# Expert tiles of a PEER mixer loaded in the order in which their places in the ring come free

## The chip, the cores and the metric

The kernel runs on one core of a Trainium2 chip. The metric is the device time in microseconds (us) of one execution. A core has a tensor engine (PE; PEld is its weight load), a vector engine (DVE), a scalar engine (ACT), GpSimd (POOL) and a sync engine (SP), which here does nothing but wait for semaphores and issue DMA loads and stores, one after the other in program order.

## The reference, cut to what matters

Two trunk layers of a diffusion backbone are computed for 128 context tokens and 256 latent tokens with 1024 channels. Each layer ends in a PEER mixer: eight heads pick 16 of 16384 single-neuron experts for each token, by product keys. This is where the change lies:

```
ue = eu[eidx]                                  # rows of expert_u, (P, 8, 16, 1024)
ve = ev[eidx]                                  # rows of expert_v
act = jax.nn.gelu(jnp.einsum('phkd,pd->phk', ue, xb), approximate=False)
return jnp.einsum('phk,phkd->pd', gate * act, ve)
```

The kernel computes this for the latent tokens densely, over all 128 x 128 experts: a "u" tile (128 experts by 1024 channels, 512 KB) gives 128 activations for each token, gates that are zero for experts not chosen are multiplied on, and a "v" tile of the same size turns the gated activations into channels. For the 128 context tokens the chosen rows are gathered instead, 256 gathers in each layer, with 128 rows of 4 KB in one gather.

## The kernel before, in words

In each layer the mixer streams 272 tiles through a ring of four places in on-chip memory (`RING = 4`): 16 tiles of the query projection, 128 u tiles and 128 v tiles. Tile e lies in place e mod 4, so tile e may be loaded once tile e-4 has left its place. The tiles have one of three kinds (`KIND`, line 151 and before):

- P (the first 64): ACT copies the tile, rounded, out of the ring (`round_tile`, line 776), and POOL subtracts to get the rest (line 704). Both parts go to one of four "split" buffers, from which PE reads them. The place is free when the rest is done.
- D: the same, with DVE making the rest (`rest`, line 2015). The place is free when this rest is done. ACT may round tile e only after PE has finished tile e-4, whose split buffer it takes. So a D tile leaves its place long before PE uses it.
- N, the unsplit tile: PE reads it in the ring itself (lines 1433 and 1504). Its place is free only when PE has finished with it.

After tile 63 five stages follow (`PHASES`), each a loop of bodies of four tiles. In this text k0 to k3 are the four steps of a body. Tiles 64 to 79 are 4 bodies of u tiles, all N. Tiles 80 to 143 and 144 to 207 are 16 bodies each of v, u, v, u, of kinds D, D, N, D. Tiles 208 to 239 and 240 to 271 are 8 bodies each of v tiles, again D, D, N, D. So in all stages from tile 80 on the unsplit tile is that of step k2.

Every engine runs its part in program order. SP issues one load after the other: `experts` (line 642) calls `load` for tile 0, 1, 2, ... 271, and `load` waits for the place (`tile_free`, lines 621 to 627) and issues (line 619). ACT, for each tile: after PE has finished tile e, round tile e+4 (if it is landed), then GELU for a u tile; also copies of the coefficients (lines 973, 981). DVE, for each step: one-hot tables for the gates of a coming group (`hots`, lines 1986 to 1996) and the gating of a group (`gate`, line 2008) in the steps k1 and k3 of the stages of tiles 80 to 207 and in every step of tiles 208 to 239; then `rest(e + 4)` if that tile is of kind D; then the rest of the coefficients (line 2025); then one or two gathered rows (`take_row`, lines 2034 and 2041; 1, 1, 2, 1 rows in the four steps). POOL issues the gathers (line 714), at most five ahead of DVE. PE: the token product with one-hot tables (line 1487), then the tile's product (lines 1425 for u, 1495 for v, 1504 for an unsplit v). PE's token product waits for the tables and gates that DVE makes in a step before.

Of the kernel before, what the change touches and what calls it, by code (L numbers as in the profile page):

```python
# [42 lines left out]
RING = 4  # L43
# [3 lines left out]
JQ = NK // QT  # L47
TL = T_LAT
GRP = TL // JQ
SEQ_TILES = 16 + NK * 2  # L50
# [66 lines left out]
def dense(n):  # L117

    return n + 1 - (SEQ_TILES if n >= POS["pw1"] else 0)
# [4 lines left out]
START = [("q", j) for j in range(16)] + [("u", j) for j in range(U_START)]  # L124
# [21 lines left out]
KIND = "P" * N_START + "".join(p.kind * p.bodies for p in PHASES)  # L146
# [8 lines left out]
def upto(kinds, e):  # L155

    return sum(KIND[:e + 1].count(k) for k in kinds)


def split_v(p):  # L160
# [108 lines left out]
def build_trunk(nc, x_t, small_d, mixer_d, w_tiles, e_u, e_v, u_rows, v_rows, y_t, s_new):  # L269
    ctx = ExitStack()  # L270
    with ctx:
# [60 lines left out]
        def sm(name, a=0, b=None):  # L332
            buf, at = (small, SM) if name in SM else (smallm, MX)
            o, n = at[name]
            return buf[:, o + a:o + (n if b is None else b)]
# [241 lines left out]
        def head_tile(i):  # L577

            if i < 4:
                return smallm[:, i * D:(i + 1) * D]  # L580
            if i < 7:
                return h_sb[:, (i - 4) * D:(i - 3) * D]
            if i == 7:
                return ar(3072 + 2 * T, D)
            return ar(ZP + A_CH * (TS + 2) + (i - 8) * D, D)
# [26 lines left out]
        @block.sync  # L612
        def _(sp):
            def put(n, src, free, count):

                if free is not None:
                    sp.wait_ge(free, count)
                sl = n % RING
                sp.dma_start(ring[:, sl * D:(sl + 1) * D], src).then_inc(w_land[sl], 16)

            def tile_free(l, e):

                if KIND[e] == "P":
                    return lo_pool, RESTS["P"] * l + upto("P", e)
                if KIND[e] == "D":
                    return lo_dve, RESTS["D"] * l + upto("D", e)
                return tile_used, SEQ_TILES * l + e + 1 + SPLIT

            def load(n, src):
                m = n - RING  # L630
                if m < 0:
                    put(n, src, None, 0)
                elif m < N_DENSE0:
                    put(n, src, dense_used, dense(m))
                elif m < POS["pw1"]:
                    put(n, src, *tile_free(0, m - N_DENSE0))
                elif m < POS["peer1"]:
                    put(n, src, dense_used, dense(m))
                else:
                    put(n, src, *tile_free(1, m - POS["peer1"]))  # L640

            def experts(l, wq):

                base = POS["peer%d" % l]
                for k, (kind, j) in enumerate(START):
                    load(base + k, w_tiles[wq + j] if kind == "q" else e_u[l, j])
                for stage in PHASES:
                    u, v = stage.u0, 0
                    for e in range(stage.first, stage.first + 4 * stage.bodies):
                        if stage.what[e % 4] == "u":  # L650
                            load(base + e, e_u[l, stage.uq * JQ + u])
                            u += 1
                        else:
                            load(base + e, e_v[l, stage.vq * JQ + v])
                            v += 1

            sp.dma_start(small[:, :], small_d).then_inc(s_small, 16)
            xd = x_t.rearrange("(c p) t -> p c t", p=P)
            for c in (0, 4):
                sp.dma_start(x3[:, c:c + 4], xd[:, c:c + 4]).then_inc(s_x, 16)  # L660
            for i in range(HEAD_T):
                sp.dma_start(head_tile(i), w_tiles[i]).then_inc(head_land[i // 2], 16)
            half = NMIXER // 2
            for n in range(N_DENSE0):
                load(n, w_tiles[HEAD_T + n])

                if n == POS["in"] + 4:
                    sp.dma_start(smallm[:, 0:half], mixer_d[:, 0:half]).then_inc(s_mixer, 16)
                if n == POS["in"] + 6:
                    sp.dma_start(smallm[:, half:], mixer_d[:, half:]).then_inc(s_mixer, 16)  # L670

            sp.wait_ge(rw_evV, RW_EV[RW_AT[(1, "S", 1)]][1])
            for d in range(2):
                sp.dma_start(s_new[d].rearrange("q p i -> p q i"), sm("s0", d * 256, (d + 1) * 256)
                             .rearrange("p (q i) -> p q i", i=HEAD)).then_inc(s_out, 16)
            experts(0, T_Q0)
            for n in range(POS["pw1"], POS["peer1"]):
                load(n, w_tiles[n - POS["pw1"] + T_PW1])
            experts(1, T_Q1)
            for c in range(0, DC, 2):  # L680
                sp.wait_ge(y_ready, c + 2)
                sp.dma_start(y_t.rearrange("(c p) t -> p c t", p=P)[:, c:c + 2], ph[:, c:c + 2]).then_inc(s_out, 16)
            sp.wait_ge(s_out, 16 * (2 + DC // 2))
# [3 lines left out]
        def _(pool):  # L687
# [8 lines left out]
            def rests(l):  # L696
# [3 lines left out]
                def rest(e):  # L700

                    r, p_ = (n0 + e) % RING, (e0 + e) % SPLIT
                    pool.wait_ge(hi_ready, ROUNDS * l + upto("PD", e))
                    pool.tensor_tensor(split[:, (2 * p_ + 1) * D:(2 * p_ + 2) * D], ring[:, r * D:(r + 1) * D],  # L704
                                       split[:, 2 * p_ * D:(2 * p_ + 1) * D].bitcast(F32), ALU.subtract)\
                        .then_inc(lo_pool, 1)
# [1539 lines left out]
```

## Time and profile before

| | us |
|---|---|
| median of 3 runs | 2995.14 (2994.09 to 2998.56) |
| the profiled execution, its own time | 2993.03 |
| span of its instructions | 2991.2 |

| engine | busy us (share of the span) |
|---|---|
| PE | 2586.3 (86%) |
| PEld | 2028.4 (68%) |
| DVE | 2202.6 (74%) |
| ACT | 873.0 (29%) |
| POOL | 1098.6 (37%) |

The core moved 641.96 MB, 215 GB/s in the mean. The profile is of one execution. A row of idle time names who ended it ("<- DMA ring<-in_e_u": a load of a u tile landed). All times are counted from the start of the span.

### The profile page before, as it was taken

How to read it: one execution, taken by the hardware profiler on the slowest of the kernel's cores; microseconds unless marked ns; L12 is line 12 of the kernel's file. 1: busy time of each engine (PE TensorE's matmuls, PEld its weight loads, DVE VectorE, ACT ScalarE, POOL GpSimd, SP SyncE). 2: the span in 40 equal slices, each digit the busy share in tenths (PEclk: the TensorE clock that was granted, in tenths of full speed). 3: DMA queues.
4: the chain of work that ended last, by engine and by line, in shares of the span. 5: the costliest groups of instructions: out<-in, count | busy, mean ns of one | idle time of the engine just before them, and what ended most of it. 6: DMA issues, size and time to landing. Idle time of an engine off the chain costs nothing.

```text
span 2991.2 us, 55108 instructions
## 1 busy us (share of the span) xinstructions
PE 2586.3 (86%) x21740; PEld 2028.4 (68%) x21740; DVE 2202.6 (74%) x4401; ACT 873.0 (29%) x1447; POOL 1098.6 (37%) x699
## 2 busy tenths in 40 slices
PE   6978888999969988887779898899869989996787
PEld 5937686699856766665457554899747767774465
DVE  2625264489968987887778793699959988897877
ACT  3322221344202222222223322545012222222233
POOL 4400000469614443443225000579424444442233
PEclk8958889999989999998989899999979999998998
DMA  6341311335657887886559224345748888885577
GB/s 252 121 162 65 132 42 58 124 127 181 223 174 275 324 318 292 322 320 247 211 187 397 90 92 141 109 153 177 255 154 324 329 300 318 320 323 210 187 277 273
DMA packets 177596, 641.96 MB, mean 215 GB/s; under 512 B 20512, under 2 KB 22560, under 8 KB 177184
## 3 DMA queue, kind: packets, MB, share of 16 engines
q1 hardware_dynamic: 103712, 371.41, 34.9%
q0 software_dynamic: 73728, 268.47, 25.0%
q8 instruction: 99, 1.62, 0.2%
q14 instruction: 57, 0.47, 0.0%
HBM read 637.96 MB, written 1.84 MB: 214 GB/s over the span
## 4 chain that ended last, share of the span: by engine, by line
PE 58%; DVE 20%; DMA 12%; issue 4%; ACT 4%; POOL 1%; SPq 1%; ACTq 0%; DVEq 0%; POOLq 0%
PE banks L1425 19%; PE banks L1495 10%; DMA ring<-in_e_u 8%; PE banks L1504 6%; PE banks L1108 5%; PE banks L1366 4%; DVE rows L2034 4%; PE banks L1180 3%; DVE split L2015 3%; DVE picks L2041 3%; ACT split L776 3%; DVE hot_i L1986 3%; DVE hot_g L1996 2%; PE banks L1487 2%; DMA ring<-in_w_tiles 2%
## 5 line engine op out<-in xcount | busy, mean ns | idle before, releaser
L1425 PE MATMUL banks<-h_parts,split 128*128 128x256 f32 (+1 forms) x6144 | 831.0, 294 | 11.1 <-POOL h_parts L721 9.7
L1425 PEld LDWEIGHTS banks<-h_parts,split 128*128 128x128 f32 x6144 | 793.5, 193 | 15.4 <-issue 9.1
L776 ACT ACTIVATE split<-ring 128x1024 fp32r<-128x1024 f32 x416 | 437.8, 1053 | 723.2 <-DMA ring<-in_e_u 517.8
L704 POOL TENSOR_TENSOR split<-ring,split 128x1024 fp32r<-128x1024 f32 x128 | 342.4, 2693 | 702.4 <-ACT split L776 701.8
L2015 DVE TENSOR_TENSOR split<-ring,split 128x1024 fp32r<-128x1024 f32 x288 | 351.4, 1220 | 285.5 <-ACT split L776 285.2
L714 POOL DMA_INDIRECT rows<-in_e_v,row_at x256 | 339.0, 1324 | 551.6 <-DVE picks L2041 507.5
L1495 PE MATMUL banks<-split,coef_parts 128*128 128x512 f32 x1920 | 509.3, 420 | 27.8 <-DVE coef_parts L2025 27.8
L714 POOL DMA_INDIRECT rows<-in_u_rows,row_at x256 | 331.9, 1296 | 515.0 <-DVE dots L2034 483.0
L1495 PEld LDWEIGHTS banks<-split,coef_parts 128*128 128x128 f32 x1920 | 379.7, 203 | 117.3 <-DVE coef_parts L2025 31.9
L1487 PEld LDWEIGHTS banks<-hot_g,hot_i 128*128 128x128 f16 x4096 | 123.4, 97 | 338.9 <-DVE hot_g L1996 297.2
L1504 PE MATMUL banks<-ring,coef_whole 128*128 128x512 f32 x768 | 349.7, 598 | 0.0
L1487 PE MATMUL banks<-hot_g,hot_i 128*128 128x32 f16 x4096 | 144.3, 178 | 229.1 <-DVE gated L2008 226.7
L2041 DVE SCALAR_TENSOR_TENSOR picks<-rows,row_gate,picks 128x1024 f32<-128x1024 f32 x252 | 315.7, 1277 | 5.1 <-DMA rows<-in_e_v,row_at 5.1
L2034 DVE CUSTOM_DVE_ANT_0 rows<-rows,h_ctx 128x1024 f32<-128x1024 f32 x256 | 304.4, 1217 | 0.0
L1504 PEld LDWEIGHTS banks<-ring,coef_whole 128*128 128x128 f32 x768 | 141.0, 191 | 141.3 <-issue 140.0
L1986 DVE TENSOR_TENSOR hot_i<-iota_h,routes_t 128x1024 f16<-128x1024 f16 x256 | 175.4, 685 | 7.1 <-PE banks L1487 7.0
L1108 PE MATMUL banks<-h_sb,ring 128*128 128x384 f32 x416 | 141.5, 500 | 2.2 <-ACT h_sb L816 2.2
L973 ACT ACTIVATE coef_parts<-gated 128x256 fp32r (+1 forms) x160 | 65.0, 411 | 264.8 <-PE banks L1495 253.4
L1996 DVE TENSOR_TENSOR hot_g<-hot_j,gate_t 128x256 f16<-128x256 f16 x512 | 126.3, 288 | 8.7
L1433 PE MATMUL banks<-h_plain,ring 128*128 128x256 f32 x512 | 128.2, 407 | 0.0
L1108 PEld LDWEIGHTS banks<-h_sb,ring 128*128 128x128 f32 x416 | 81.4, 196 | 59.6 <-issue 5.3
L1433 PEld LDWEIGHTS banks<-h_plain,ring 128*128 128x128 f32 x512 | 101.7, 204 | 14.4
(281 smaller groups left out, 2765.4 us busy)
## 6 DMA issues: line engine op xcount, KB each, us to landing
ring<-in_e_u SPq DMA_DIRECT2D x256, 512.0 KB, 7.0
ring<-in_e_v SPq DMA_DIRECT2D x256, 512.0 KB, 7.3
ring<-in_w_tiles SPq DMA_DIRECT2D x167, 512.0 KB, 4.5
arena<-in_w_tiles SPq DMA_DIRECT2D x9, 512.0 KB, 16.5
rows<-in_u_rows,row_at POOLq DMA_INDIRECT x256, 6.9
rows<-in_e_v,row_at POOLq DMA_INDIRECT x256, 7.1
smallm<-in_w_tiles SPq DMA_DIRECT2D x4, 512.0 KB, 9.0
x_sb<-in_x_t SPq DMA_DIRECT2D x2, 768.0 KB, 6.7
```

The source lines that it names most:

```text
L704: pool.tensor_tensor(split[:, (2 * p_ + 1) * D:(2 * p_ + 2) * D], ring[:, r * D:(r + 1) * D], split[:, 2 * p_ * D:(2 * p_ + 1) * D].bitcas ...
L714: pool.indirect_dma_start(row_slot(n), None, table, bass.IndirectOffsetOnAxis(ap=row_at[:, s:s + 1], axis=0))\
L776: act.activation(split[:, 2 * p_ * D:(2 * p_ + 1) * D], ring[:, r * D:(r + 1) * D], ACT.Copy)\
L1108: mm = pe.matmul(out, wt(n, c), rhs[c], start=(c == 0), stop=(c == DC - 1))
L1425: mm = pe.matmul(out, part(e, x, c * P, (c + 1) * P), hp4[:, y, c, t0:], start=(c == 0 and x == 0 and y == 0), stop=(c == DC - 1 and x == 1))
L1487: mm = pe.matmul(bank[(7, 4)[s % 2]][:, x * JQ:(x + 1) * JQ], oh_i[:, s % 2, x, :], oh_g[:, s % 2, x, y, :], start=(y == 0), stop=(y == 1))
L1495: mm = pe.matmul(bank[2 * b + hf][:, :], cp4[:, sl, x, b * P:(b + 1) * P], part(e, y, hf * 512, (hf + 1) * 512), start=False, stop=True, s ...
L1504: mm = pe.matmul(bank[2 * b + hf][:, :], coef_whole[:, sl * TL + b * P:sl * TL + (b + 1) * P], ring[:, r + hf * 512:r + (hf + 1) * 512], s ...
L1986: dve.tensor_tensor(pairs(oh_i[:, s]), pairs(iota_h[:, :].unsqueeze(1).to_broadcast([P, GRP, P])), routeT[:, 0, t].unsqueeze(2).to_broadca ...
L2015: dve.tensor_tensor(split[:, (2 * p_ + 1) * D:(2 * p_ + 2) * D], ring[:, r * D:(r + 1) * D], split[:, 2 * p_ * D:(2 * p_ + 1) * D].bitcast ...
L2034: dve.tensor_tensor_reduce(row_, row_, h_ctx[:, :], 1.0, 0.0, ALU.mult, ALU.add, dots[:, s:s + 1]).then_inc(row_used, 1)
L2041: dve.scalar_tensor_tensor(row_sum[:, s % 2], row_, row_gate[:, s:s + 1], row_sum[:, s % 2], ALU.mult, ALU.add).then_inc(row_used, 1)
```

## The change

SP's loads of the 272 tiles are no longer issued in the order 0, 1, 2, ... The tiles' sources are first collected in a list, and the loads are then issued in `LOAD_ORDER`, which sorts the tiles by an assumed time at which the tile four before leaves its place: e + 1 for an N tile, e - 2.5 for any other. Place, semaphore, wait and size of each single load stay, and so does the order of the loads within one place.

```
+def place_free(e):
+    return e + 1 if e >= 0 and KIND[e] == "N" else e - 2.5
+
+LOAD_ORDER = sorted(range(SEQ_TILES), key=lambda e: place_free(e - RING))
 ...
             def experts(l, wq):
                 base = POS["peer%d" % l]
-                for k, (kind, j) in enumerate(START):
-                    load(base + k, w_tiles[wq + j] if kind == "q" else e_u[l, j])
+                tiles = [w_tiles[wq + j] if kind == "q" else e_u[l, j] for kind, j in START]
                 for stage in PHASES:
                     u, v = stage.u0, 0
                     for e in range(stage.first, stage.first + 4 * stage.bodies):
                         if stage.what[e % 4] == "u":
-                            load(base + e, e_u[l, stage.uq * JQ + u])
+                            tiles.append(e_u[l, stage.uq * JQ + u])
                             u += 1
                         else:
-                            load(base + e, e_v[l, stage.vq * JQ + v])
+                            tiles.append(e_v[l, stage.vq * JQ + v])
                             v += 1
+                for e in LOAD_ORDER:
+                    load(base + e, tiles[e])
```

Worked out, the order is 0 to 80 as before, then 84, 81, 85, 82, 83, then 87, 88, 89, 86, then 91, 92, 93, 90, and so on in fours to 267, 268, 269, 266, and 271, 270 at the end. So the load of the unsplit tile 86 (step k2) stands behind those of 87 (k3) and of 88 and 89 (k0 and k1 of the body after).

## Rows read from the trace of the kernel before

**Rows 1.** Stretches of 15 bodies: window, length, busy by engine; tiles 80 to 207, both layers.

```profile
core 0: us, PE busy (x) PEld busy (x) DVE busy (x) ACT busy (x) POOL busy (x), PEclk, DMA share, GB/s
908.09:1126.33 218.24, 199.07 (x1503) 153.66 (x1502) 192.65 (x356) 65.14 (x104) 99.01 (x74) 0.99 0.87 318
1151.03:1368.23 217.20, 197.91 (x1502) 152.33 (x1501) 194.86 (x307) 65.03 (x104) 100.97 (x74) 1.00 0.87 321
...
2225.74:2441.03 215.29, 199.06 (x1503) 153.90 (x1501) 192.38 (x356) 65.30 (x104) 98.75 (x74) 0.99 0.88 323
2465.58:2684.76 219.18, 200.29 (x1503) 155.41 (x1502) 195.95 (x308) 65.32 (x104) 100.87 (x75) 0.98 0.87 319
```

**Rows 2.** Chain that ended last, one piece in tiles 80 to 143: start, us, what.

```profile
1100.47 8.06 DMA ring<-in_e_u
```

**Rows 3.** Waits of DVE in the first four stretches: us in total, times, longest.

```profile
DVE split L2015 <- ACT split L776: 23.5, 16, 2.7
...
DVE split L2015 <- ACT split L776: 20.3, 14, 2.4
...
DVE split L2015 <- ACT split L776: 20.8, 14, 3.0
...
DVE split L2015 <- ACT split L776: 21.0, 14, 2.4
```

**Rows 4.** SP's loads in one body of tiles 144 to 207: start, us, instruction.

```profile
1283.49 0.33 SPq L619 DMA_DIRECT2D ring<-in_e_v  x1
1283.87 0.43 SPq L619 DMA_DIRECT2D ring<-in_e_u  x1
...
1285.78 0.33 SPq L619 DMA_DIRECT2D ring<-in_e_u  x1
```

**Rows 5.** ACT in that body (idle time before in brackets).

```profile
1291.38 1.06 ACT L776 ACTIVATE split<-ring 128x1024 fp32r<-128x1024 f32 x1 [7.35 <-DMA ring<-in_e_u]
```

**Rows 6.** DVE in that body.

```profile
1280.07 1.22 DVE L2015 TENSOR_TENSOR split<-ring,split 128x1024 fp32r<-128x1024 f32 x1
...
1284.55 1.21 DVE L2015 TENSOR_TENSOR split<-ring,split 128x1024 fp32r<-128x1024 f32 x1
...
1292.47 1.23 DVE L2015 TENSOR_TENSOR split<-ring,split 128x1024 fp32r<-128x1024 f32 x1 [1.34 <-ACT split L776]
...
1294.81 1.22 DVE L2015 TENSOR_TENSOR split<-ring,split 128x1024 fp32r<-128x1024 f32 x1
```

**Rows 7.** PE in that body.

```profile
1284.76 0.56 PE L1487 MATMUL banks<-hot_g,hot_i 128*128 128x32 f16 x16 [1.29 <-DVE gated L2008]
1285.17 3.12 PE L1425 MATMUL banks<-h_parts,split 128*128 128x256 f32 x24
...
1294.63 1.88 PE L1504 MATMUL banks<-ring,coef_whole 128*128 128x512 f32 x4
```

**Rows 8.** Two bodies: one in which PE waited for nothing, the one shown.

```profile
1222.61:1235.51 12.90, 12.90 (x102) 10.22 (x101) 10.46 (x17) 4.33 (x7) 5.71 (x5) 1.00 0.93 321
...
1279.87:1294.63 14.76, 13.24 (x102) 10.14 (x101) 13.29 (x20) 4.33 (x7) 6.77 (x5) 1.00 0.87 325
```

**Rows 9.** Landing of the ring's loads with a record, tiles 147 to 203, then 244 to 263.

```profile
DMA to landing us min/median/max: 5.9/7.8/11.0
...
DMA to landing us min/median/max: 5.8/7.1/8.9
```

**Rows 10.** DVE between the stages, before tile 144.

```profile
1139.30 1.22 DVE L2015 TENSOR_TENSOR split<-ring,split 128x1024 fp32r<-128x1024 f32 x1 [1.96 <-ACT split L776]
```

**Rows 11.** Into tile 80: the rest of tile 80 on DVE, SP's load of tile 81.

```profile
857.62 1.23 DVE L2015 TENSOR_TENSOR split<-ring,split 128x1024 fp32r<-128x1024 f32 x1 [7.27 <-ACT split L776]
...
868.73 0.33 SPq L619 DMA_DIRECT2D ring<-in_e_u  x1
```

**Rows 12.** A body of tiles 208 to 239, a body of tiles 240 to 271.

```profile
1459.93:1480.51 20.58, 15.35 (x114) 10.52 (x111) 16.27 (x30) 4.51 (x8) 4.37 (x4) 0.92 0.58 204
...
1586.55:1598.21 11.66, 11.66 (x46) 8.28 (x45) 10.02 (x12) 4.62 (x7) 6.92 (x6) 1.00 1.02 403
```

## The prediction

> **What bounds the kernel now.** I read the page first: PE is busy for 86% of the span, DVE for 74%, so neither is the bound everywhere, and the answer must come stage by stage. The change moves loads of tiles from 80 on; before tile 80 the order is as it was. So I took the two stages of 16 bodies (tiles 80 to 207) by windows from the start of the unsplit tile in the first body to its start in the last, 15 bodies each, in both layers [rows 1]. Their lengths add up to 218.24 + 217.20 + 215.29 + 219.18 = 869.91 us for 60 bodies, 14.50 us a body. PE needs 12.90 us for a body in which it waits for nothing [rows 8], so 1.60 us a body are lost.
>
> The chain of waits names what is lost: it runs through loads of u tiles, one in every second body, each in the manner of the one of 8.06 us [rows 2]. The waits of PE alone would have pointed at DVE. One body shows the mechanism. PE ends the unsplit tile (step k2) at 1283.47. Only then SP, which stood at the load that takes this tile's place, issues it (1283.49), and right behind it those of k3 and k0 of the next body; k1's comes at 1285.78, when its place is free [rows 4]. ACT has idled 7.35 us when k3's tile lands, and rounds it at 1291.38 [rows 5], though PE had finished the tile whose buffer it takes at 1285.17 + 3.12 = 1288.29 [rows 7]. DVE, which has come to that tile's rest in its program, waits 1.34 us for ACT [rows 6]. Behind this rest stand the one-hot tables and gates without which PE may not go on: PE waits for them 1.29 us [rows 7]. In the four stretches DVE waits only for this, 23.5 + 20.3 + 20.8 + 21.0 = 85.6 us [rows 3].
>
> **What the change does, part by part.** (1) *k3's load goes ahead of the unsplit tile's.* The place that k3's next tile takes is free when DVE has made the rest of the tile before in that place, which in this body ends at 1292.47 + 1.23 = 1293.70 [rows 6]; the unsplit tile ends at 1294.63 + 3.60, about 1298.2 [rows 7]. The load thus goes out 4.5 us earlier. It was 3.1 us late against PE (1291.38 against 1288.29), so ACT will no longer wait for it but for PE, and will have rounded at about 1289.4. DVE comes to the rest at 1292.47 - 1.34 = 1291.13, so its wait goes wholly.
>
> (2) *k0's and k1's loads.* k0's goes out 2 us earlier, when its rest is made (1294.81 + 1.22 = 1296.03 against 1298.6); k1's place is the last to come free (1285.76, its load 1285.78 [rows 4, 6]), after the unsplit tile has ended, so its time does not move. Both were not what DVE waited for in this body: worth nothing by themselves.
>
> (3) *The unsplit tile's load goes behind k1's.* Now it is issued at 1283.49, then at about 1285.78 + 0.4 = 1286.2, 2.7 us later. PE comes to this tile 1294.63 - 1284.76 = 9.87 us after it began the token product of k3 [rows 7], and that start is set by DVE and moves with it. The load has 1294.6 - 1286.2 = 8.4 us. The landings on record in this stretch are those of k3 (with one load ahead of it) and k1; they took 5.9 to 11.0 us, median 7.8 [rows 9]. The unsplit tile will have one load just ahead of it, as k3's has now (8.06 us [rows 2]), and less of a burst: four loads in 2.3 us become two pairs of spread ones. So I take 7.8 us, 0.6 us before it is needed, and cost (3) at nothing. If the cover goes, the bounds are 5.9 us (nothing) and 11.0 us (2.6 us late).
>
> **The new period.** With its wait gone DVE is next. From one rest of k0 to the next it took 1294.81 - 1280.07 = 14.74 us, of which it waited 1.34: 13.40 us [rows 6]. Over the four stretches it is (869.91 - 85.6) / 60 = 13.07 us a body, since DVE enters a stage ahead of PE and uses that up. PE's floor is 12.90 us. Ends: 12.90 (everything hidden, saving 95.9 us in all 60 bodies) and 13.40 (saving 65.9). I take 13.25, nearer to the row of a body than to the mean, because not every body's wait will vanish to the last tenth: 60 x (14.50 - 13.25) = 75 us.
>
> (4) *Between the stages.* At the last body of each of the two stages DVE waits in the same way before it can make the last gate, 1.96 us before tile 144 [rows 10]. PE stands idle meanwhile. Twice in a layer, two layers: 4 x 1.9 = 7.6 us saved, between 0 and 4 x 3 (the longest such wait in the stretches is 3.0 [rows 3]).
>
> (5) *Into tile 80.* Here 84 stands ahead of 81, and 85 ahead of 82. 84's place is free when the rest of tile 80 is made, 857.62 + 1.23 = 858.85; 81 went out at 868.73 [rows 11] and so is not held back: 9.9 us of cover. What is gained is that 84 and 85 land long before they can be rounded. Nothing either way; if the cover were gone, each held load would cost a few us, once in a layer.
>
> (6) *Tiles 208 to 239.* A body takes 20.58 us at 204 GB/s with PE busy for 15.35 [rows 12]; in the chain it goes PE, ACT's round, DVE's rest and gates, PE, without a load. Nothing, at most 1 us in the first body.
>
> (7) *Tiles 240 to 271.* PE is busy for the whole 11.66 us, with the DMA engines at a share of 1.02 and 403 GB/s [rows 12]. There is nothing to gain, but something to lose: PE comes back to an unsplit tile 11.66 - 3.60 = 8.06 us after it has ended one, and the loads on record took 5.8 to 8.9, median 7.1 [rows 9]. The later issue is the risk; earlier k loads make k1's rest earlier and so move the gate in front of the unsplit tile's load away. I take nothing; the worst is 0.84 us a body (8.9 - 8.06) for 30 bodies, 25 us.
>
> **A ceiling of the memory.** The body above moved 14.76 us x 325 GB/s = 4.80 MB [rows 8]; at 13.25 us that is 362 GB/s, under the 403 GB/s that rows 12 show for a body of the last stage. The Trainium skill, page "DMA: Bandwidth & Descriptors", section "Specifications", gives about 358 GB/s of HBM for one core. By it, no body could be under 4.80 MB / 358 GB/s = 13.4 us (an estimate from that page), the saving in the bodies would be 66 us, and the queues would be full with latencies to match. The 403 GB/s in the row disagree, so I do not use it. The same page, section "Queues, rings and completion order", says that a load's semaphore write lands only after all earlier writes of that DMA engine, across its queues; by that rule the unsplit tile would now wait for three later tiles' bytes. It speaks against this change; no row here separates the two.
>
> **The sum.** 2993.03 (the profiled execution, 1.8 us over its span) - 75 - 7.6 = 2910.4. The median of the runs is 2.1 us above the profiled one: 2912.5 us, forecast 2912.
>
> **Rivals.**
> *B, the unsplit tile lands somewhat late.* PE then lags DVE. DVE tolerates a lag of about 0.9 us before its rests of k0 wait; beyond a landing of 9.3 us each us goes into the body: 13.25 + (L - 9.3). For it: medians of 7.8 leave 0.6 us only, and the rate rises by a tenth. Against: the burst is broken up. At L = 10 us the body takes 13.95: 60 x 0.55 = 33 us saved, 7.6 more between the stages, and half of the worst of (7), 12 us, lost: 2995.1 - 29, about 2966.
> *C, nothing.* The wait is taken over by another late thing (a gathered row, a rest of k0), DVE still idles 1.4 us a body: 2995. Against: rows 3 name no other wait.
> *D, slower: the unsplit tile's load is the new late one.* Its place is the only one that comes free after PE, and its load now starts last. The turning point is a landing of 9.3 + 1.25 = 10.55 us, above which a body takes more than 14.50. At the 11.0 us of rows 9: 60 x 0.45 = 27 us, and 25 us in the last stage: 2995.1 + 52 = 3047. Against: one load in the whole record took 11.0.
>
> **Chances.** A, the forecast, 0.76, with its own range from 2895 (12.90 a body and 4 us between the stages: 2995.1 - 95.9 - 4) to 2930 (13.40 a body gives 2995.1 - 65.9 - 7.6 = 2921.6, and some 8 us may be lost in the last stage). B 0.13 (2930 to 2985), C 0.05, D 0.06. The range of 8 in 10 reaches from A's low end into B: 2895 to 2955. 0.2% is 6 us, about what a measurement of this kernel can tell from no change. Faster: A and nearly all of B, 0.88. Same: C, 0.05. Slower: D and the tail of C, 0.07.
>
> **What would show it.** In the profile after: SP's loads of a body no longer in a group behind the unsplit tile's product but one by one behind DVE's rests, the unsplit tile's last; ACT's idle time before its rounds put down to PE instead of loads; DVE's wait for ACT in the four stretches under 15 us in place of 85.6; bodies of 12.9 to 13.4 us; a DMA rate of about 360 GB/s there. Wrong would be: PE idle at line 1504 until a load lands (B or D), a new wait of DVE for gathered rows (C), bodies of tiles 240 to 271 above 11.66 us (part 7), a longer way from tile 79 to tile 80 (part 5).

## The result, and the profile after

The changed kernel takes 2877.55 us (median of 4 runs, 2873.30 to 2882.46), the kernel before beside it 2994.61. The ratio is 0.9618, with a 95% interval of 0.9597 to 0.9640: 117 us less. I had forecast 2912, 83 us less, with a range from 2895 to 2955. The direction and the mechanism in the bodies held; of a saving of 117 us the forecast lacked 34, and the time lies below the range. Executions of a kernel now and then fall into a slower state, with a lower granted clock in the records than the others: one of the four runs of late_rests_old_order (3267.7 us) did, and it is left out of the numbers below.

The page of the changed kernel, its parts on busy time and on the chain that ended last (by engine, then by line; ten lines of code came in, so line 1504 is now 1514 and 2015 is 2025):

```profile
PE 2562.9 (89%) x21740; PEld 2016.4 (70%) x21740; DVE 2201.5 (77%) x4401; ACT 877.7 (31%) x1447; POOL 1121.0 (39%) x699
...
PE 55%; DVE 32%; issue 4%; DMA 3%; ACT 3%; POOL 1%; SPq 1%; ACTq 0%; DVEq 0%
```

The second of these lines was, on the page of the kernel before,

```profile
PE 58%; DVE 20%; DMA 12%; issue 4%; ACT 4%; POOL 1%; SPq 1%; ACTq 0%; DVEq 0%; POOLq 0%
```

DMA in the chain goes from 12% to 3%, DVE from 20% to 32%. DVE's busy time is the same (2202.6 before); what has gone is time in which everything waited for a load, and the chain now runs through DVE's work instead.

The four stretches of 15 bodies, by the same windows as in [rows 1]: the last two columns are the share of the DMA engines and GB/s.

```profile
core 0: us, PE busy (x) PEld busy (x) DVE busy (x) ACT busy (x) POOL busy (x), PEclk, DMA share, GB/s
910.28:1106.21 195.93, 195.49 (x1503) 153.00 (x1502) 193.79 (x359) 66.44 (x104) 103.61 (x75) 1.00 0.96 354
1126.36:1323.97 197.61, 195.64 (x1502) 152.66 (x1501) 195.47 (x308) 66.43 (x104) 103.84 (x75) 1.00 0.95 351
2165.97:2361.77 195.80, 195.45 (x1503) 153.07 (x1502) 193.65 (x359) 66.47 (x104) 102.59 (x75) 1.00 0.96 353
2382.17:2579.66 197.49, 195.53 (x1502) 152.68 (x1501) 195.34 (x308) 66.45 (x104) 102.64 (x75) 1.00 0.96 352
sum 786.83, PE 782.11 PEld 611.41 DVE 778.25 ACT 265.79 POOL 412.68; mean PE 195.53 PEld 152.85 DVE 194.56 ACT 66.45 POOL 103.17
```

60 bodies take 786.83 us, 13.11 each, where they took 14.50. PE and DVE are both busy for 99% of it. In all four stretches DVE has no wait left that the view of waits would list (85.6 us before [rows 3]). ACT's longest wait in the second stretch, before and after:

```profile
ACT split L776 <- DMA ring<-in_e_u: 105.3, 24, 8.0
```

```profile
ACT split L786 <- PE banks L1435: 77.4, 30, 3.0
```

ACT now waits for PE, which frees its buffers, and no longer for loads [rows 5]. One body shows it. SP's loads, in the order k3, k0, k1 and the unsplit tile, then k3 and k0 of the next body:

```profile
1214.86 0.33 SPq L628 DMA_DIRECT2D ring<-in_e_u  x1
1217.19 0.33 SPq L628 DMA_DIRECT2D ring<-in_e_v  x1
1221.67 0.33 SPq L628 DMA_DIRECT2D ring<-in_e_u  x1
1222.04 0.43 SPq L628 DMA_DIRECT2D ring<-in_e_v  x1
1228.23 0.33 SPq L628 DMA_DIRECT2D ring<-in_e_u  x1
1230.56 0.33 SPq L628 DMA_DIRECT2D ring<-in_e_v  x1
```

ACT, DVE and PE in that body:

```profile
1224.29 1.06 ACT L786 ACTIVATE split<-ring 128x1024 fp32r<-128x1024 f32 x1 [2.98 <-PE banks L1435]
```

```profile
1220.42 1.21 DVE L2025 TENSOR_TENSOR split<-ring,split 128x1024 fp32r<-128x1024 f32 x1
...
1226.93 1.27 DVE L2025 TENSOR_TENSOR split<-ring,split 128x1024 fp32r<-128x1024 f32 x1
```

```profile
1217.15 3.60 PE L1514 MATMUL banks<-ring,coef_whole 128*128 128x512 f32 x8
1220.64 0.56 PE L1497 MATMUL banks<-hot_g,hot_i 128*128 128x32 f16 x16
...
1230.51 1.88 PE L1514 MATMUL banks<-ring,coef_whole 128*128 128x512 f32 x4
```

The unsplit tile ends at 1217.15 + 3.60 = 1220.75; its place is loaded again at 1222.04, 1.3 us later, behind k1's load, which goes out when DVE has made k1's rest (1220.42 + 1.21 = 1221.63). Until PE needs it (1230.51) there are 8.5 us. I had put this at 8.4. DVE makes k3's rest at 1226.93 without a wait.

The loads land sooner than the 5.9, 7.8 and 11.0 us and the 5.8, 7.1 and 8.9 us of [rows 9]. The view has no landing of an unsplit tile in either trace; in the one before it has those of k1 and k3 alone, in the one after those of k0, k1 and k3. The same view (minimum, median, maximum), in tiles 144 to 203 and in the last stage:

```profile
DMA to landing us min/median/max: 4.6/6.1/7.1
DMA to landing us min/median/max: 4.5/5.5/6.9
```

Where the time went, from the starts of PE's products in the two traces (us, both layers together):

| stretch | before | after | saved | predicted |
|---|---|---|---|---|
| up to the first product of the first mixer (nothing changed) | 562.0 | 566.4 | -4.4 | 0 |
| tile 64 to the unsplit tile 82 | 245.3 | 241.8 | 3.5 | 0 |
| 60 bodies of tiles 80 to 207 | 869.9 | 786.8 | 83.1 | 75 |
| unsplit tile 142 to 146 | 49.3 | 40.6 | 8.7 | 3.8 |
| unsplit tile 206 to 210 | 54.5 | 48.4 | 6.1 | 3.8 |
| seven bodies each of tiles 208 to 239 | 290.7 | 282.2 | 8.5 | 0 |
| unsplit tile 242 to unsplit tile 270 | 164.1 | 163.7 | 0.5 | 0 |
| from tile 271 to the next layer's products, or to the end | 51.9 | 41.5 | 10.5 | 0 |

The rows add up to 116.4; all that has no row, from the first product to tile 64 and the dense part between the layers for the most part, took 0.2 more, and the spans differ by 2991.2 - 2875.1 = 116.1. The first row shows how far a single execution can be trusted: nothing differs there, and yet over all 13 traces of this study tile 64 begins between 774.9 and 789.7 us. So 15.3 of the 34 us missed are in the bodies and between the stages, whose terms were sized too small, and 19.0 are at two places at which I had expected nothing.

### The profile page after: what moved, and what is told of

The parts are those of the page before. It is cut to its first block, busy times and chain, and to the rows that moved or that the text cites. A ratio compares the mean times of both kernels' runs of the same rounds, so it can differ in the third digit from the quotient of the medians.

```text
span 2875.1 us, 55108 instructions
## 1 busy us (share of the span) xinstructions
PE 2562.9 (89%) x21740; PEld 2016.4 (70%) x21740; DVE 2201.5 (77%) x4401; ACT 877.7 (31%) x1447; POOL 1121.0 (39%) x699
## 4 chain that ended last, share of the span: by engine, by line
PE 55%; DVE 32%; issue 4%; DMA 3%; ACT 3%; POOL 1%; SPq 1%; ACTq 0%; DVEq 0%
PE banks L1435 17%; PE banks L1505 11%; DVE rows L2044 8%; DVE split L2025 6%; PE banks L1118 5%; DVE picks L2051 4%; PE banks L1376 4%; PE banks L1514 4%; DVE hot_i L1996 4%; PE banks L1190 3%; DVE hot_g L2006 3%; DVE gated L2018 2%; DMA ring<-in_w_tiles 2%; DVE hot_j L2000 2%; ACT split L786 2%
## 5 line engine op out<-in xcount | busy, mean ns | idle before, releaser
L1435 PE MATMUL banks<-h_parts,split 128*128 128x256 f32 (+1 forms) x6144 | 824.8, 293 | 11.6 <-POOL h_parts L731 10.3
L724 POOL DMA_INDIRECT rows<-in_e_v,row_at x256 | 352.7, 1378 | 482.8 <-DVE picks L2051 444.8
L724 POOL DMA_INDIRECT rows<-in_u_rows,row_at x256 | 340.3, 1329 | 443.9 <-DVE dots L2044 411.9
L2051 DVE SCALAR_TENSOR_TENSOR picks<-rows,row_gate,picks 128x1024 f32<-128x1024 f32 x252 | 315.7, 1277 | 1.6 <-DMA rows<-in_e_v,row_at 1.6
L2044 DVE CUSTOM_DVE_ANT_0 rows<-rows,h_ctx 128x1024 f32<-128x1024 f32 x256 | 304.1, 1217 | 0.0
```

The source lines that it names most:

```text
L724: pool.indirect_dma_start(row_slot(n), None, table, bass.IndirectOffsetOnAxis(ap=row_at[:, s:s + 1], axis=0))\
L1435: mm = pe.matmul(out, part(e, x, c * P, (c + 1) * P), hp4[:, y, c, t0:], start=(c == 0 and x == 0 and y == 0), stop=(c == DC - 1 and x == 1))
L2044: dve.tensor_tensor_reduce(row_, row_, h_ctx[:, :], 1.0, 0.0, ALU.mult, ALU.add, dots[:, s:s + 1]).then_inc(row_used, 1)
L2051: dve.scalar_tensor_tensor(row_sum[:, s % 2], row_, row_gate[:, s:s + 1], row_sum[:, s % 2], ALU.mult, ALU.add).then_inc(row_used, 1)
```

## The experiments

All ratios are to the kernel before, run beside it on the same chip; its own bodies take 14.55 / 14.48 us, and its medians in the five sets of runs were 2994.6 to 2998.8 us. The first row is the changed kernel.

| run | median us | ratio (95%) | a body, tiles 80 to 143 / 144 to 207, first layer |
|---|---|---|---|
| changed kernel | 2877.6 | 0.9618 (0.9597 to 0.9640) | 13.06 / 13.17 |
| k3_load_first | 2891.5 | 0.9639 (0.9602 to 0.9677) | 13.31 / 13.31 |
| unsplit_load_third | 2873.5 | 0.9583 (0.9543 to 0.9623) | 13.06 / 13.18 |
| entry_order_undone | 2879.0 | 0.9602 (0.9565 to 0.9639) | 13.06 / 13.17 |
| unsplit_load_fifth | 3179.7 | 1.0595 (1.0549 to 1.0641) | 16.93 / 17.15 |
| new_order_to_205 | 2905.1 | 0.9703 (0.9666 to 0.9740) | 13.07 / 13.18 |
| new_order_from_206 | 2977.6 | 0.9932 (0.9910 to 0.9955) | 14.65 / 14.71 |
| new_order_light_rows | 2871.2 | 0.9583 (0.9547 to 0.9620) | 13.12 / 12.96 |
| old_order_light_rows | 3002.4 | 1.0018 (1.0001 to 1.0036) | 14.69 / 14.62 |
| late_rests_new_order | 2805.8 | 0.9354 (0.9324 to 0.9383) | 13.07 / 13.17 |
| late_rests_old_order | 2929.6 | 0.9778 (0.9738 to 0.9817) | 14.37 / 14.42 |
| late_rests_from_76 | 2781.7 | 0.9273 (0.9247 to 0.9299) | 13.06 / 13.18 |

**Which load had to go first.** The first three of these runs change only the list.

```
LOAD_ORDER = list(range(86))
for _e in range(86, SEQ_TILES, 4):
    LOAD_ORDER += [e for e in (_e + 1, _e, _e + 2, _e + 3) if e < SEQ_TILES]   # k3_load_first
    #                          _e + 1, _e + 2, _e, _e + 3                      # unsplit_load_third
    #                          _e + 1, _e + 2, _e + 3, _e                      # entry_order_undone
```

> Only one part of the change: from tile 86 on the load of k3's tile goes ahead of the unsplit tile's (87, 86, 88, 89, ...); the loads of k0 and k1 stay behind it, and tiles 80 to 85 are loaded in their old order. Theory 1 (the late load: what cost time was that DVE's rest of k3's tile waited for a load that stood behind the unsplit tile's place): most of the gain of 117 us is here. k0's tile, loaded 0.4 us after the unsplit tile ends and landing some 8 us later, may hold DVE by about 0.6 us a body, so 2880 to 2915 us, bodies of 13.1 to 13.7 us. Theory 2 (the burst: the gain is that four loads no longer start within 2.3 us, so that each lands sooner): three loads still start together behind the unsplit tile, and at most half of the gain appears: above 2935 us, bodies above 13.8 us.

> The load of the unsplit tile goes behind those of k3 and k0, but ahead of k1's (87, 88, 86, 89, ...); tiles 80 to 85 in their old order. Theory 1: k1's place is free only after the unsplit tile has ended in the kernel before, so its place in the order hardly matters: the whole gain, 2876 to 2884 us. Theory 2: two loads in a pair behind the unsplit tile's place, so a gain between that of the run with k3's load alone in front and the full one.

Measured: with k3's load alone in front 2891.5 us and bodies of 13.3 us; with k0's in front too, 2873.5 us; with k1's as well 2879.0 (entry_order_undone, below). So one load, k3's, carries about nine tenths of the gain, and k1's place in the order is worth nothing that can be measured. That falls as the theory of the late load says. The theory of the burst, which wanted bodies over 13.8 us, is out as the main cause: in the run k3_load_first the loads of the bodies of tiles 144 to 207 take about midway between before and after (7.8 and 6.1 us in the median) to land

```profile
DMA to landing us min/median/max: 5.8/7.0/9.2
```

and yet DVE's wait for ACT there is down from 20.3 us to

```profile
DVE split L2027 <- ACT split L788: 1.3, 3, 0.8
```

What is left is the load of k0's tile, which here still stands behind the unsplit tile's. In tiles 80 to 143 the bodies are 0.25 us longer than in the changed kernel, 3.7 us in 15, and DVE waits 4.4 us; an example of what ACT waits for there stands below it:

```profile
DVE split L2027 <- ACT split L788: 4.4, 7, 1.5
```

```profile
1074.27 1.06 ACT L788 ACTIVATE split<-ring 128x1024 fp32r<-128x1024 f32 x1 [2.05 <-DMA ring<-in_e_v]
```

Of the two v tiles of a body only k0's is rounded, so this is k0's load. In unsplit_load_third, with k0's load in front too, those waits are gone. Against the changed kernel's trace, 10.8 us of k3_load_first's loss lie in the 60 bodies, 2.8 at tiles 142 to 146 and 3.7 in the first two bodies of tiles 208 to 239.

**The entry to tile 80.**

> The changed order from tile 86 on (87, 88, 89, 86, ...), but tiles 80 to 85 in their old order. The trace of the changed kernel shows the way from tile 64 to the end of tile 79 shorter by 2.1 and 1.0 us in the two layers, with a higher granted clock. Theory 1: that is the clock's doing and not the order's, since 84's and 85's loads only come earlier than they can be rounded: within 3 us of the changed kernel, 2875 to 2881. Rival: the early loads of 84 and 85 are worth 3 us and more: 2881 to 2890.

Measured: 2879.0 us, within the run to run spread of the changed kernel, and the way from tile 64 to 79 is as short with the old order of tiles 80 to 85 (102.4 us in the first layer) as in the changed kernel (102.6; before 104.8). So the 3.5 us of the table do not come from 84 and 85 being loaded early. Over all runs this way took 102.3 to 104.8 us with the old order of these tiles and 102.6 to 103.9 with the new one. What sets it I have not settled; the granted clock differs: from 852 us to the first unsplit v tile it was 0.70 of full speed in the trace before and 0.76 in the one after, and the products after PE's pauses took 6.35 and 5.05 us.

**How much later the unsplit tile's load may go.**

```
-    LOAD_ORDER += (_e + 1, _e + 2, _e + 3, _e)
+    LOAD_ORDER += (_e + 2, _e + 3, _e + 5, _e)       # _e + 5 is k3 of the body after next; 87 goes first, once
```

> The load of the unsplit tile goes one further back, behind that of k3 of the body after next as well (87, 88, 89, 91, 86, ...). That load waits for the rest of k3's tile, some 6.4 us after k1's rest, so the unsplit tile's load is issued about 8 us after DVE's gates of k1 and needed 2 us later. Theory 1, with the landing times of the changed kernel (median 6.1 us): the unsplit tile lands 4 us late and each body of tiles 80 to 207 takes 16 to 18 us, more than in the kernel before; tiles 240 to 271 lose too: 3040 to 3250 us. If the unsplit tile had more slack than I reckon (rival): 2878 to 2960.

Measured: 3179.7 us, 6% slower than before, bodies of 16.9 to 17.3 us. PE's waits in 15 bodies of tiles 144 to 207 (us in total, times, longest):

```profile
PE banks L1516 <- DMA ring<-in_e_v: 40.2, 15, 4.6
```

PE now waits in each body for the unsplit tile to land, 2.7 us in the mean. Its own work takes 1.4 us a body more than in the changed kernel as well (217.08 against 195.64 us in 15 bodies, at a granted clock of 0.90 against 1.00); the two together are about the 4.0 us by which the bodies are longer. Since PE waits for it, the landing of the unsplit tile can be read here: from SP's issue to PE's start it is 4.5 to 8.8 us in tiles 86 to 206 of both layers. The stage of tiles 240 to 271 goes from 11.65 to 15.6 us a body. One step more in the same direction turns the gain of 117 us into a loss of 182 us. My rival D was a real mechanism. The change stops short of it: in the changed kernel the unsplit tile has 8.3 us or more in the bodies of tiles 80 to 207, and 8.0 us in those of tiles 240 to 271.

**Whose loads give the gain at tiles 208 and on.**

```
LOAD_ORDER = sorted(range(SEQ_TILES), key=lambda e: place_free(e - RING) if e < 206 else e)
LOAD_ORDER = sorted(range(SEQ_TILES), key=lambda e: place_free(e - RING) if e >= 206 else e - RING - 10)
```

> The changed order up to tile 205, the old order from 206 on. Between the two traces 8.1 us of the gain lie in the first bodies of tiles 208 to 239 (both layers) and 8.7 us between the last unsplit tile and the transposes at a layer's end, which my prediction held at nothing. Theory A: they come from the loads of those stages themselves (k3's load behind the unsplit tile's there too, and then the last gathers late), so both are lost again: about 2877.6 + 17 to 22 = 2894 to 2900 us. Theory B: they come from DVE's lead, carried over from the stages before: 2875 to 2882 us.

> The old order up to tile 205, the changed order from 206 on: the complement of the run with the changed order up to 205. Theory A (the loads of those stages themselves): 17 to 22 us less than the kernel before, 2972 to 2978 us, with bodies of tiles 80 to 207 still 14.5 us. Theory B (DVE's lead carried over): within 6 us of the kernel before, 2989 to 2996.

Measured: 2905.1 us, 27 us above the changed kernel, and 2977.6 us, a ratio of 0.9932, which is 20 us; the bodies of tiles 80 to 207 keep to their own order's 13.1 and 14.7 us. That is theory A, the loads of these stages themselves, though the first run lost 5 us more than the 22 I had allowed it. The place of each part is plain too: without the new order from 206 on, tiles 206 to 210 take 27.5 us again (24.1 with it), the seven bodies after it 147.8 us (141.0), and the way from tile 271 to the next products 24.2 us (17.7). All are of the first layer.

**What bounds the bodies, before and after.** In both orders DVE's work was cut by some 2.7 us a body and nothing else. These two kernels leave out part of the context tokens' sums, so they serve to measure only.

```
 def take_row(g, cheap=False):
     ...
+    c = 128 if cheap else D                      # cheap: steps k1, k2 of tiles 80 to 207
-    dve.tensor_tensor_reduce(row_, row_, h_ctx[:, :], ...
+    dve.tensor_tensor_reduce(row_[:, 0:c], row_[:, 0:c], h_ctx[:, 0:c], ...
     ...
-    dve.scalar_tensor_tensor(row_sum[:, s % 2], row_, row_gate[:, s:s + 1], row_sum[:, s % 2], ...
+    dve.scalar_tensor_tensor(row_sum[:, s % 2, 0:c], row_[:, 0:c], row_gate[:, s:s + 1], row_sum[:, s % 2, 0:c], ...
```

> The changed kernel with DVE's work made lighter: the rows gathered for the steps k1 and k2 of tiles 80 to 207 are worked on in 128 of their 1024 columns (part of the context tokens' dot products and sums is left out). It takes some 3 us a body off DVE and nothing off PE, loads or gathers. If DVE is what bounds the changed kernel's bodies of 13.1 to 13.4 us, all bodies fall to PE's 12.91 us: 60 x 0.2 = 12 us, and DVE comes earlier to the last gate of a stage: together 15 to 35 us less than the changed kernel, 2843 to 2863. If the loads or the gathers bound them: 2870 to 2880.

> The same lighter DVE work (128 of 1024 columns of the rows of k1 and k2 of tiles 80 to 207; part of the context tokens' sums is left out) in the old order of loads. The rows of k1 and k2 lie before the rest that waits for k3's load. Theory 1: DVE gets to that rest 3 us earlier and waits there 3 us longer; the chain from the unsplit tile's end through the load to PE is as long as before, so bodies stay at 14.4 to 14.7 us and the time at 2985 to 2996 us. Rival (DVE's total work is the bound before too, and its wait only a symptom): 30 us and more are gained, 2900 to 2965.

Measured in the old order: 3002.4 us, no gain at all, bodies of 14.6 us. DVE's busy time and its only wait of more than 1 us in 15 bodies of tiles 144 to 207 are

```profile
1137.99:1357.24 219.25, 199.81 (x1502) 156.71 (x1501) 153.89 (x307) 66.12 (x104) 87.79 (x75) 0.98 0.86 318
```

```profile
DVE split L2025 <- ACT split L786: 63.0, 18, 6.2
```

DVE works 41 us less than in [rows 1] and waits 43 us more (63.0 against 20.3 [rows 3]), at the same place. That is what a late load looks like, and it is the sharpest proof in this case: all the time taken off DVE went into the wait. In the new order the same cut brings the bodies of tiles 144 to 207 from 13.17 to 12.96 us, PE's own 12.9, so there DVE was the bound. Bodies of tiles 80 to 143 stayed at 13.12. The total gained 6 us only (2871.2), less than the 15 I had expected at least. PE's waits in the stretch of tiles 80 to 143:

```profile
PE banks L1514 <- DMA ring<-in_e_v: 2.3, 3, 1.0
```

With DVE out of the way the unsplit tile's landing shows up, three times: the next bound is that near. The bodies of tiles 208 to 239 also took 3 to 5 us more than in the changed kernel. That is in the first two of them, and it is PE's own work at a lower granted clock. These two bodies in the first layer, changed kernel and light rows (PE's busy time stands second, its granted clock third from the end):

```profile
1348.06:1386.68 38.62, 30.59 (x224) 20.62 (x219) 31.86 (x60) 7.79 (x13) 8.96 (x8) 0.92 0.66 217
...
1337.35:1380.49 43.14, 34.94 (x224) 23.61 (x219) 31.91 (x60) 7.78 (x13) 8.94 (x8) 0.80 0.59 195
```

PE is busy 4.35 us longer for the same products, of the 4.5 us by which they are longer. The granted clock of such a stretch is a mean of parts at full speed (2.4 GHz) and parts at half (1.2 GHz). Why more of it was at half here no run shows.

**A faster version.** Both kernels spend 20.5 us on a body of tiles 208 to 239, with no engine busy for all of it [rows 12]. DVE's rest for tile e + 4 waits until PE has finished tile e, and ahead of PE's next step stand the tables that DVE makes behind this rest. The rest itself is needed by PE only four tiles later.

```
+    while late: late.pop(0)()                                   # behind the gates of the next step
     if e + SPLIT < SEQ_TILES and KIND[e + SPLIT] == "D":
-        rest(e + SPLIT)
+        late.append(lambda e=e: rest(e + SPLIT))
     if k in split_v(stage) and i + 1 < stage.bodies:
-        coef_lo(at, i + 1, k)
+        late.append(lambda at=at, i=i, k=k: coef_lo(at, i + 1, k))
     ...
+    while late and (at != 3 or last step of the stage): late.pop(0)()   # from_76: at not in (0, 3)
```

> The changed kernel, and in tiles 208 to 239 DVE makes each rest (and the rest of the coefficients) one step later: behind the tables and gates of the next step instead of ahead of them. These bodies take 20.5 us in both kernels, with PE busy for 15.4 and DVE for 16.3, in a ring of PE, ACT's round, DVE's rest, DVE's tables, PE. If that ring is what bounds them, taking the rest out of it brings them to DVE's own work, 16.3 to 17.5 us: 16 bodies x 3 to 4.2 us = 48 to 67 us less, 2810 to 2832. If the loads, which the later rests hold up by a step, take over as the bound: 2850 to 2880.

> The same shift of DVE's rests in tiles 208 to 239, in the old order of loads. In the old order the load of k3 waits for the unsplit tile there too; with bodies of 16 to 17 us it would be late as in tiles 80 to 207 (bodies that fit a chain of load, round and rest). Theory 1: the bodies of tiles 208 to 239 come to 16.5 to 18 us, 40 to 60 us less than the kernel before, 2935 to 2955, and the gain of the new order with it is 117 us or more. If the order does not matter there: both shifts gain the same.

> The changed order, DVE's rests one step later in tiles 208 to 239 as before, and now also in the steps of tiles 76 to 79, where DVE stands at the rests of 80, 81 and 83 (idle 7 to 10 us each time, until load, landing and round are done) while PE waits for the tables and gates behind them: 18.6 us of idle PE in front of the token products of the first layer. If the in-order rest ahead of the gates is the cause, PE runs on through tile 77 while 80 lands, and half of it or more goes: 10 to 18 us less in each layer, 2770 to 2790 us. If the loads, which can only start when PE has finished tiles 76 to 79, bound this stretch by themselves: 2800 to 2808 us.

Measured: 2805.8 us, 72 us below the changed kernel and better than I expected; the seven bodies of tiles 208 to 239 take 113.1 us, 16.2 each, where they took 141.0. In these seven bodies DVE is busy for 111.21 of 113.13 us (the third of the engines), so it is the bound now:

```profile
1341.01:1454.14 113.13, 99.02 (x763) 66.88 (x759) 111.21 (x209) 32.21 (x49) 31.44 (x28) 1.00 0.79 255
```

In the old order the same edit gives 2929.6 us, 67 us below the kernel before by the ratio, in bodies of 16.2 to 16.4 us. So, with the rests late, the order hardly matters to these bodies; the new order is worth some 124 us on top, not less than without the shift. With the rests of tiles 80 to 83 made later too, 2781.7 us, a ratio of 0.9273: tile 64 to 79 takes 89.5 us in place of 102.6. It is the fastest kernel of this study.

## Why the prediction was right in kind and too small

What failed is the sum, in the terms for the ends of the stages. Parts (6) and (7) were put at nothing and were worth 8.5 and 10.5 us, part (4) was put at 7.6 us and was worth 14.8, and the new period was off by 0.14 us a body, 8.1 us in all. The common step is that I priced the wait for k3's load by the steady bodies, and did not look for it in full at the last gate of a stage, in the first bodies of tiles 208 to 239 and behind the last tile, where it reaches the last gather of a layer.

**What bounded the kernel: right.** The load behind the unsplit tile's place, ACT's round, DVE's rest, PE. The light rows in the old order and k3's load alone in front show it, each in its own way.

**(1) k3's load: right.** ACT's wait for it and the wait of DVE are gone, and this load alone makes nine tenths of the gain.

**(2) k0's and k1's loads: half right.** k1's is worth nothing (unsplit_load_third is as fast as entry_order_undone, which differs from it by k1's load alone). k0's I put at nothing as well; between k3_load_first and these two lie 18 and 12 us. In the body I read, DVE did not wait for k0's tile, but that body was 1.4 us longer than it would be: a load that is in time for a slow body need not be in time for a fast one.

**(3) The unsplit tile's load: right, and tight.** PE never waited for it, with 8.5 us to land. How long it took is on record only in unsplit_load_fifth, 4.5 to 8.8 us; the other loads of the changed kernel took 6.1 us in the median and 7.1 at most in tiles 144 to 203. I took 7.8 from the kernel before, where four loads went out within 2.3 us. Rival B (a landing over 9.3 us) did not happen.

**The new period: the term was too small, 75 for 83.1 us.** I had 13.07 us a body from the stretches less DVE's waits, and 13.40 from one body. I took 13.25, nearer to the single body; it came to 13.11. The single row was right for what it was: the last eight bodies of tiles 144 to 207 take 13.35. But the first bodies of each stage run at PE's 12.91, until DVE's lead from the pause between the stages is used up, and in tiles 80 to 143 the bodies behind them take 13.1 only. There a row costs DVE 1.22 us (the dot product, L2044) and later 1.28 (the sum, L2051), five times a body. The mean over the stretches, which holds all these, was the better witness.

**(4) Between the stages: too small, 7.6 for 14.8 us.** I counted DVE's last wait, 1.96 us. But DVE also came to that wait late, pushed back by the bodies before. From the start of the last unsplit tile to the last gate it was 1140.44 - 1126.33 = 14.1 us before and 1116.60 - 1106.21 = 10.4 us after: 3.7 us, of which 1.7 are DVE's smaller lag. PE's first product after the pause is 0.8 us shorter as well (4.61 for 5.43 us), after 5.38 us of idle time in place of 7.75; the granted clock is at half for part of both products, and at full speed, in the body of the changed kernel shown above (at 1224.01), 12 such matmuls take 2.91 us. After:

```profile
1118.54 4.61 PE L1505 MATMUL banks<-split,coef_parts 128*128 128x512 f32 x12 [5.38 <-DVE coef_parts L2035]
```

**(5) The entry to tile 80: right.** Nothing came of it, or nothing that can be told from the spread of the runs.

**(6) Tiles 208 to 239: wrong, 0 to 1 for 8.5 us.** I looked at a body in the steady part, where no load is in the ring of waits, and did not look at the first two bodies, where one is. It is a load of this stage itself: new_order_from_206, with the old order up to there, has the short first bodies too (19.49 and 19.41 us in the first layer). In the first body before, ACT stood for the load of k3's tile and DVE for ACT:

```profile
1407.33 1.06 ACT L776 ACTIVATE split<-ring 128x1024 fp32r<-128x1024 f32 x1 [2.17 <-DMA ring<-in_e_v]
...
1408.42 1.23 DVE L2015 TENSOR_TENSOR split<-ring,split 128x1024 fp32r<-128x1024 f32 x1 [5.53 <-ACT split L776]
```

That wait of DVE is 2.90 us in the same place of the trace after. In the first layer the first body takes 22.54 us before and 19.30 after, the second 20.75 and 19.31, and the others 20.5 to 20.6 in both. Not all of it is the wait. In these two bodies PE was busy for 32.84 us before and 30.59 after in the first layer, 32.11 and 30.73 in the second, at granted clocks of 0.84 and 0.89 before and 0.92 after. So 3.6 of the 8.1 us saved there are the same products done faster, behind shorter pauses. The first layer before, to be read against the changed kernel's row above:

```profile
1395.99:1439.28 43.29, 32.84 (x223) 22.21 (x220) 31.89 (x60) 7.88 (x13) 8.93 (x8) 0.84 0.56 195
```

**(7) Tiles 240 to 271: right for PE, and the tail missed.** PE is busy throughout in both. But DVE, waiting for k3's round and through it for k3's load, ran late against PE, which nothing on PE shows: in the first layer before it made k3's rest 10.8 to 11.6 us after the start of the unsplit product, after it 7.9 to 8.0. It hands this lag to the gathers, since POOL may run only five ahead of DVE: the last one went out 2.6 us after the start of the last unsplit product (1647.38 against 1644.82), and goes out 0.7 us ahead of it now (1591.36 against 1592.06). In the kernel before, the chain at the layer's end was the last gather, its 8.14 us and DVE's sum behind it:

```profile
1647.38 8.14 DMA rows<-in_e_v,row_at
1655.52 0.02 issue
1655.55 1.29 DVE picks L2041
```

In the kernel after it is PE's own last products and ACT's copies:

```profile
1592.22 3.43 PE banks L1514 x8
1595.66 2.79 PE banks L1505 x12
...
1598.55 2.08 ACT gated L1029 x4
```

The two layers together save 10.5 us. The row of the gather stood in the chain of the kernel before, and no step of my sum asked which engine ends a layer.

**The ceiling of the memory.** The bodies run at 351 to 356 GB/s, and the stage of tiles 240 to 271 still at 409 GB/s in one body:

```profile
1557.10:1568.76 11.66, 11.66 (x46) 8.27 (x45) 10.59 (x12) 4.53 (x7) 8.10 (x6) 1.00 1.02 409
```

The Trainium skill's 358 GB/s ("DMA: Bandwidth & Descriptors", "Specifications") does not hold as a limit here, by this row and the 403 GB/s of [rows 12]; the page works it out as half of a stack's 716 GB/s for each of two cores, and here one core ran. The bodies of tiles 80 to 207 do not speak against it: my 13.4 us rested on 4.80 MB in one body, and by the rows of the four stretches a body moves 13.11 us x 353 GB/s = 4.63 MB, which at 358 GB/s takes 12.9 us. The rule of the same page's "Queues, rings and completion order" would have made the unsplit tile wait for the bytes of the tiles loaded ahead of it. Of these, k3's went out 7.2 us earlier in the body shown, and the longest landing on record in this stretch is 7.1 us; k1's went out just ahead. PE did not wait for an unsplit tile in the changed kernel, so whatever the rule cost lay within the 8.5 us that were there; no run separates it.

**The range.** Its low end was 12.90 us a body (95.9 us saved, where 83.1 came) and 4 us between the stages (14.8 came), and zero for all that I had put at nothing (19.0 came). The terms (4), (6) and (7) were all wrong in one direction, and the range had next to nothing for them.

## What to carry to other kernels

A queue that waits in program order is as late as its latest entry: sort loads by the time their places come free, and check which consumer each load has, since one of the three moved loads carried nine tenths of the gain and one step further cost 182 us. To tell a late load from a busy engine, take work off the engine: here 41 us less work became 43 us more waiting. When a wait goes in a long loop, price the ends of the loop as well, the first body of the next stage and whatever ends the stage, because the same wait can stand there in a different ring, and an engine's lag is handed on to whatever comes last; and do not let an in-order engine stand at a wait whose result is needed tiles later, ahead of work that is needed now.

## What the runs showed of the hardware

Loads of 512 KB landed sooner when the same bytes were asked for more evenly. The median for the u tiles (k1 and k3) of tiles 144 to 207 was 7.8 us with four loads going out together, 7.1 in k3_load_first, 6.6 in unsplit_load_third and 6.0 in the changed kernel, while the rate rose from 324 to 347, 352 and 352 GB/s. I had expected the latency to rise with the rate. No run holds the rest still while it changes the spacing alone.

PE is slower for a while behind a pause. Its first 12 matmuls took 4.61 us behind 5.38 us of idle time and 5.43 us behind 7.75, where such matmuls take 2.91 at full speed. And equal work can cost a different time in different runs: the first two bodies of tiles 208 to 239 kept PE busy for 30.59 us at a granted clock of 0.92 and for 34.94 at 0.80.
